# A head's normalisation statistic in the recurrent stage: from one product of ones to two rounded ones, issued a tile later

### What does this kernel compute?

```python
def rmsnorm(x, gain):
    xf = x.astype(jnp.float32)
    y = xf * lax.rsqrt(jnp.mean(xf * xf, axis=-1, keepdims=True) + EPS)
    return (y * gain.astype(jnp.float32)).astype(x.dtype)

def hgrn2_mixer(h, w_in, lower_bound, norm_gain, w_o):
    proj = h @ w_in                        # 1024 x 4096
    q, f, i, g = jnp.split(proj, 4, axis=-1)
    q = jax.nn.silu(q)
    forget = lb + (1.0 - lb) * jax.nn.sigmoid(f.astype(jnp.float32))
    log_f = jnp.log(forget)
    k = -jnp.expm1(log_f)
    ...
    o = hgrn2_chunk_scan(heads(q, HG_KEY_DIM), heads(k, HG_KEY_DIM),
                         heads(i, HG_VAL_DIM), heads(log_f, HG_KEY_DIM))
    ...
    o = rmsnorm(o, norm_gain).reshape(bsz, seq, D_MODEL)   # over the 128 values of each head
    o = o * jax.nn.sigmoid(g)
    return o @ w_o
```

### What was edited?

For the six heads whose output runs beside a projection, ScalarE writes two squares of the values, one rounded (fp32r) and one in float32, and GpSimd writes the difference of the two, after its differences for levels 0 to 2. The sum is then two fp32r products with a rounded matrix of ones, accumulated in one bank, in place of one float32 product. On TensorE they come behind the next projection tile and two more levels; ScalarE's Ln and Exp come behind the split of the fourth tile's weights, its high part of the output behind the copy of the turned keys; VectorE's factor and gate come behind the third tile's weight remainder, and the remainder of the output behind the two evacuations that follow. The high and low squares use the output buffers of the last head, which is written later. The two draining heads stay as they were. A semaphore of the set-up is merged into another to make room for the new one (left out below), and the ones matrix is rounded once at the start.

```diff
@@
         mod = sb("mod", [P, 2, MOD_TILES], F32)
         small = sb("small", [P, 32], F32)
         sml = sb("sml", [P, 64], F32)
-        sb("space", [P, 144], F32)
+        ones_r = sb("ones_r", [P, P], F32R)
+        sb("space", [P, 16], F32)
 
         x = sb("x", [P, KT, SEQ], F32)
         h_hi = sb("h_hi", [P, KT, SEQ], F32R)
@@
             split_hi(act, At(2))
             split_hi(act, At(3))
             rstd_act(act, 0)
+            act.wait_ge(mats_in_sem, 16)
+            act.activation(ones_r[:], mats[:, M_ONES], ACT.Copy)
             for n, src in enumerate((qn[0], kn[0])):
                 act.wait_ge(au_ready, n + 1)
                 act.activation(first_sq[n], src, ACT.Square).then_inc(att_unit.sq_ready, 1)
@@
         sd_b, st_h = scr2[:, 8], scr2[:, 9]
         eb_b, qr_b, kl_b, kt_b = *(scr2[:, i] for i in (11, 13, 14)), scr2[:, 15, 0:3 * P]
         h_ls, h_turn, h_unit = LogSig("h_ls", ls_b), Turn("h_v", ps_t), Unit("h_unit", M_ONES, P, hsq_b, hrstd_b)
-        hu_ready = ev("hu_ready")
+        hu_ready, hsq_low = ev("hu_ready"), ev("hsq_low")
+        hsq_hi, hsq_lo = a_hi0[:, HG_HEADS - 1], a_lo0[:, HG_HEADS - 1]
+
+        def hg_square_act(act, b):
+
+            if b.rep:
+                act.wait_ge(h_unit.stat_ready, b.v)
+            act.activation(hsq_hi, ps_o[:], ACT.Square)
+            act.activation(hsq_b, ps_o[:], ACT.Square).then_inc(h_unit.sq_ready, 1)
+
+        def hg_low_pool(pool, b):
+
+            pool.wait_ge(h_unit.sq_ready, b.of(1, 1))
+            nc.gpsimd.tensor_tensor(hsq_lo, hsq_b, hsq_hi.bitcast(F32), ALU.subtract).then_inc(hsq_low, 1)
+
+        def hg_stat_pe(pe, b):
+
+            if b.rep:
+                pe.wait_ge(h_unit.ln_done, b.v)
+            pe.wait_ge(h_unit.sq_ready, b.of(1, 1))
+            nc.tensor.matmul(ps_s[:], ones_r[:], hsq_hi, start=True, stop=False)
+            pe.wait_ge(hsq_low, b.of(1, 1))
+            nc.tensor.matmul(ps_s[:], ones_r[:], hsq_lo, start=False, stop=True).then_inc(h_unit.stat_ready, 1)
+
         hkf_ready, hk_ready, hb_ready, hc_ready = ev("hkf_ready"), ev("hk_ready"), ev("hb_ready"), ev("hc_ready")
         hdk_ready, hkp_ready = ev("hdk_ready"), ev("hkp_ready")
         hqe_ready, hq_ready, hsg_ready = ev("hqe_ready"), ev("hq_ready"), ev("hsg_ready")
@@
             if a:
                 for n in (0, 1, 2):
                     hg_level_pe(pe, a, n)
-            if b: h_unit.pe_stat(pe, b)
             if g: gemm(pe, t + 1, 1, h_rhs, ALL, True, True, None, (hu_ready, g.of(4)) if g.rep else None)
             if a:
                 for n in (3, 4):
                     hg_level_pe(pe, a, n)
+            if b: hg_stat_pe(pe, b)
             if g: gemm(pe, t + 2, 0, h_rhs, ALL, True, True, None, (hu_ready, g.of(4, 1)))
             if g: h_turn.pe(pe, g, u1_b, (hu_ready, g.of(4, 2)))
             if a: hg_key_turn_pe(pe, a)
@@
             if b:
                 act.wait_ge(hpv_ready, b.of(1, 1))
                 act.wait_ge(holo_ready, b.v)
-                h_unit.act_square(act, b, ps_o[:])
+                if g: hg_square_act(act, b)
+                else: h_unit.act_square(act, b, ps_o[:])
             if a: hg_e_act(act, a, 2)
             if g: split_hi(act, t + 2)
             if g and g.rep == 0: rstd_act(act, 2)
             if a and g: hg_e_act(act, a, 3)
             if a: hg_last_act(act, a, 3)
             if g: hg_front_act(act, g, 0)
-            if b: h_unit.act_rstd(act, b, hot_ready, b.v)
+            if b and not g: h_unit.act_rstd(act, b, hot_ready, b.v)
             if drain: split_hi(act, At(T_HG_O + 2))
             if drain: hg_e_act(act, a, 3)
             if g: hg_last_act(act, g, 0)
-            if b:
+            if b and not g:
                 act.wait_ge(hog_ready, b.of(1, 1))
                 act.activation(a_hi0[:, b.v], on_b, ACT.Copy).then_inc(hohi_ready, 1)
             if g: split_hi(act, t + 3)
+            if b and g: h_unit.act_rstd(act, b, hot_ready, b.v)
             if a: hg_e_act(act, a, 7)
             if a: hg_e_act(act, a, 4)
             if a: hg_e_act(act, a, 5)
@@
                 act.wait_ge(hkt_turned, a.of(1, 1))
                 act.wait_ge(hupd_ready, a.v)
                 act.activation(kt_b, ps_s[:, 0:3 * P], ACT.Copy).then_inc(hkt_ready, 1)
+            if b and g:
+                act.wait_ge(hog_ready, b.of(1, 1))
+                act.activation(a_hi0[:, b.v], on_b, ACT.Copy).then_inc(hohi_ready, 1)
             if g: split_hi(act, t + 4)
             if drain: split_hi(act, At(T_HG_O + 3))
             if a: hg_e_act(act, a, 6)
@@
                 mask = lvmask[:, N_MASKS - 1].unsqueeze(1).to_broadcast([P, ST, P])
                 nc.vector.copy_predicated(blocks(sd_b, P), mask, blocks(ps_z[0], P)).then_inc(hsel_done, 1)
 
+        def hg_out_dve(dve, b):
+
+            dve.wait_ge(h_unit.rstd_ready, b.of(1, 1))
+            dve.wait_ge(holo_ready, b.v)
+            nc.vector.scalar_tensor_tensor(ot_b, ps_o[:], vec("hgg"), hrstd_b, ALU.mult,
+                                           ALU.mult).then_inc(hot_ready, 1)
+            dve.wait_ge(hot_ready, b.of(1, 1))
+            dve.wait_ge(hsg_ready, b.of(1, 1))
+            for dst, *src in zip(natural(on_b), *(permuted(v) for v in (ot_b, sg[b.rep % 2]))):
+                ins = nc.vector.tensor_tensor(dst, *src, ALU.mult)
+            ins.then_inc(hog_ready, 1)
+
         def hg_dve(dve, g, a, b):
             drain = a and not g
             if a:
@@
                 hg_qk_dve(dve, a, 3)
             if g: split_lo_dve(dve, g.map(4, T_HG) + 2)
             if g: hg_front_dve(dve, g, 0, 1)
-            if b:
-                dve.wait_ge(h_unit.rstd_ready, b.of(1, 1))
-                dve.wait_ge(holo_ready, b.v)
-                nc.vector.scalar_tensor_tensor(ot_b, ps_o[:], vec("hgg"), hrstd_b, ALU.mult,
-                                               ALU.mult).then_inc(hot_ready, 1)
-                dve.wait_ge(hot_ready, b.of(1, 1))
-                dve.wait_ge(hsg_ready, b.of(1, 1))
-                for dst, *src in zip(natural(on_b), *(permuted(v) for v in (ot_b, sg[b.rep % 2]))):
-                    ins = nc.vector.tensor_tensor(dst, *src, ALU.mult)
-                ins.then_inc(hog_ready, 1)
+            if b and not g: hg_out_dve(dve, b)
             if drain:
                 hg_sel_dve(dve, a, 2)
                 hg_qk_dve(dve, a, 3)
-            if b:
+            if b and not g:
                 dve.wait_ge(hohi_ready, b.of(1, 1))
                 nc.vector.tensor_tensor(a_lo0[:, b.v], on_b, a_hi0[:, b.v].bitcast(F32),
                                         ALU.subtract).then_inc(holo_ready, 1)
@@
                 hg_qk_dve(dve, a, 5)
             if drain: split_lo_dve(dve, At(T_HG_O + 2))
             if g: split_lo_dve(dve, g.map(4, T_HG) + 3)
+            if b and g: hg_out_dve(dve, b)
             if a:
                 hg_qk_dve(dve, a, 7)
             if drain:
@@
                 hg_sums_dve(dve, g)
                 hg_front_dve(dve, g, 2, 0)
                 hg_front_dve(dve, g, 1, 1)
+            if b and g:
+                dve.wait_ge(hohi_ready, b.of(1, 1))
+                nc.vector.tensor_tensor(a_lo0[:, b.v], on_b, a_hi0[:, b.v].bitcast(F32),
+                                        ALU.subtract).then_inc(holo_ready, 1)
             if a:
                 hg_sel_dve(dve, a, 5)
                 hg_qk_dve(dve, a, 6)
@@
         def hg_pool(pool, g, a, b):
             for l in EXP_HG:
                 if a: hg_d_pool(pool, a, l)
+                if b and g and l == 2: hg_low_pool(pool, b)
 
 
 
```

More of the change, by code:

```diff
@@ L168, in build_program @@
         reset_ready = sem("reset_ready")
-        reset_c_ready = sem("reset_c_ready")
         vecs_in_sem, mats_in_sem, late_in = sem("vecs_in_sem"), sem("mats_in_sem"), sem("late_in")
@@ L2242, in b2_dve @@
                     dve.wait_ge(b_ls.ready, n.v + 1)
-                    dve.wait_ge(reset_c_ready, 2)
+                    dve.wait_ge(reset_ready, 4)
                     nc.vector.tensor_tensor_scan(gb_b[p], reset_c[:], gx_b[p], 0.0, ALU.mult, ALU.add).then_inc(gb_ready, 1)
@@ L2451, in _ @@
             nc.vector.memset(reset[:, 0:HALF:P], 0.0).then_inc(reset_ready, 1)
-            nc.vector.memset(reset_c[:], 1.0).then_inc(reset_c_ready, 1)
-            dve.wait_ge(reset_c_ready, 1)
-            nc.vector.memset(reset_c[:, 0:SEQ:CHUNK], 0.0).then_inc(reset_c_ready, 1)
+            nc.vector.memset(reset_c[:], 1.0).then_inc(reset_ready, 1)
+            dve.wait_ge(reset_ready, 3)
+            nc.vector.memset(reset_c[:, 0:SEQ:CHUNK], 0.0).then_inc(reset_ready, 1)
             nc.vector.memset(small[:, 0:1], EPS).then_inc(matr_ready, 1)
```

### Where does the old version spend its time?

The page is one execution under the profiler, slowest core; times in us unless marked ns, Lnnn a source line. Parts: engine busy times, 40 slices in busy tenths (PEclk is TensorE's granted clock), DMA queues, the critical chain, the costliest instruction groups (busy, mean ns, idle before and its releaser), DMA issues.

```text
span 1765.5 us, 28652 instructions
## 1 busy us (share of the span) xinstructions
PE 1750.1 (99%) x9800; PEld 1365.5 (77%) x9800; DVE 1043.6 (59%) x1638; ACT 882.6 (50%) x1346; POOL 912.6 (52%) x1087
## 2 busy tenths in 40 slices
PE   8999999999999999999999999999999999999999
PEld 5666778888888888787788888888777777777777
DVE  6777767621563379898776314643646565745462
ACT  6777754421343356667454323433466565565562
POOL 5444436665675534444266655766544436544343
PEclk9999999999999999999999999999999999999999
DMA  5121114432453322222244324432222212222212
GB/s 190 52 69 55 63 66 168 169 111 95 162 170 101 100 87 73 73 72 72 73 150 171 121 98 139 169 128 96 72 84 71 72 62 84 84 72 72 72 60 96
DMA packets 49636, 176.41 MB, mean 100 GB/s; under 512 B 5632, under 2 KB 5760, under 8 KB 49536
## 3 DMA queue, kind: packets, MB, share of 16 engines
q1 hardware_dynamic: 42192, 148.36, 25.5%
q10 hardware_dynamic: 7344, 26.74, 4.2%
HBM read 172.98 MB, written 2.10 MB: 99 GB/s over the span
## 4 chain that ended last, share of the span: by engine, by line
PE 92%; DVE 5%; ACT 2%; issue 1%; DMA 0%; POOL 0%; SPq 0%; DVEq 0%; ACTq 0%; POOLq 0%
PE ps_g L250 20%; PE ps_g L257 20%; PE ps_g L254 19%; PE ps_zt L250 7%; PE ps_zt L257 7%; PE ps_zt L254 7%; PE ps_s L2024 1%; PE ps_zt L530 1%; PE ps_s L423 1%; PE ps_zt L2079 1%; PE ps_o L549 1%; PE ps_zt L539 1%; PE ps_o L2097 1%; DVE scr L346 1%; PE ps_zt L1361 1%
## 5 line engine op out<-in xcount | busy, mean ns | idle before, releaser
L230 POOL TENSOR_TENSOR w_lo<-raw,w_hi 128x256 fp32r<-128x256 f32 x936 | 785.9, 870 | 698.5 <-ACT w_hi L222 683.4
L222 ACT ACTIVATE w_hi<-raw 128x1024 fp32r<-128x1024 f32 x272 | 286.8, 1054 | 329.6 <-PE ps_zt L257 243.2
L250 PE MATMUL ps_g<-h_hi,w_hi 128*128 128x512 f32 x1208 | 328.2, 407 | 0.1
L254 PE MATMUL ps_g<-h_lo,w_hi 128*128 128x512 f32 x1208 | 306.9, 390 | 0.0
L257 PE MATMUL ps_g<-h_hi,w_lo 128*128 128x512 f32 x1208 | 306.6, 390 | 0.0
L250 PEld LDWEIGHTS ps_g<-h_hi,w_hi 128*128 128x128 f32 x1208 | 221.0, 188 | 71.3 <-issue 27.6
L254 PEld LDWEIGHTS ps_g<-h_lo,w_hi 128*128 128x128 f32 x1208 | 226.8, 188 | 48.9 <-issue 0.2
L257 PEld LDWEIGHTS ps_g<-h_hi,w_lo 128*128 128x128 f32 x1208 | 226.6, 188 | 48.3 <-POOL w_lo L230 0.3
L367 DVE TENSOR_TENSOR scr<-ps_zt,scr 128x512 f32<-128x512 f32 x32 | 22.1, 692 | 251.7 <-PE ps_zt L257 251.7
L1205 ACT ACTIVATE scr<-ps_g 128x512 f32<-128x512 f32 x64 | 38.3, 598 | 187.2 <-PE ps_g L257 187.2
L250 PE MATMUL ps_zt<-a_hi,w_hi 128*128 128x512 f32 x512 | 126.4, 389 | 0.0
(11 more groups left out here) (251 smaller groups left out, 2383.8 us busy)
## 6 DMA issues: line engine op xcount, KB each, us to landing
raw<-weights SPq DMA_DIRECT2D x271, 512.0 KB, 3.5
scr<-ada_weights ACTq DMA_DIRECT2D x48, 512.0 KB, 4.4
x<-x_tiles SPq DMA_DIRECT2D x8, 256.0 KB, 5.6
y<-x SPq DMA_DIRECT2D x8, 256.0 KB, 3.0
scr<-csil_dram ACTq DMA_DIRECT2D x2, 512.0 KB, 5.1
lvmask<-level_masks SPq DMA_DIRECT2D x1, 960.0 KB, 9.0
raw<-weights ACTq DMA_DIRECT2D x1, 512.0 KB, 4.5
mats<-squares SPq DMA_DIRECT2D x1, 448.0 KB, 7.3
```

Of the source, the lines that this page charges most:

```text
L222: nc.scalar.activation(w_hi[:, t.rep % 2], raw[:, raw_slot(t)], ACT.Copy).then_inc(whi_ready, 1)
L230: ins = nc.gpsimd.tensor_tensor(w_lo[:, t.rep % 2, ks], raw[:, raw_slot(t), ks], w_hi[:, t.rep % 2, ks].bitcast(F32), ALU.subtract)
L250: nc.tensor.matmul(bank[:], w_hi[:, t.rep % 2, kk], rhs(k)[0], start=(first and n == 0), stop=False)
L254: nc.tensor.matmul(bank[:], w_hi[:, t.rep % 2, kk], rhs(k)[1], start=False, stop=False)
```

### What were the times without the change?

| what | value |
|---|---|
| time, median of 3 runs | 1767.52 us (1767.19 to 1767.68) |
| time of the profiled execution | 1767.3 us |
| its span in the trace | 1765.5 us |
| TensorE (PE) busy | 1750.1 us, 99% |
| VectorE (DVE) busy | 1043.6 us, 59% |
| ScalarE (ACT) busy | 882.6 us, 50% |
| GpSimd (POOL) busy | 912.6 us, 52% |
| chain that ended last | PE 92%, DVE 5%, ACT 2%, issue 1% |
| GpSimd's weight remainder, 128x256 (L230) | 936 times, mean 870 ns |

### Did it help?

The kernel now needs 1.4% more time.

The changed kernel takes 1792.21 us at the median of 4 runs (1791.29 to 1794.13), the kernel before 1767.44 us beside it: slower by 24.8 us, ratio 1.0138 (95% interval 1.0127 to 1.0150). The profiled execution has a span of 1789.5 us against 1765.5, 24.0 us more. The whole of it arises in the recurrent stage: its first level products start at 650.45 us (650.49 before), and the output projection behind it takes its last columns from 904.56 us on (880.55 before).

The account below looks back on a forecast made before the run. TensorE was taken to bound the recurrent stage. A net loss of 1.2 us a head plus 0.3 allowed for ScalarE and GpSimd, 6 x 1.5 = 9 us, gave 1776 us, range 1766 to 1783.

Parts of the forecast that it names:

- The mechanism: Recurrent stage, ahead of a head's last level: TensorE waits about 1.75 us for VectorE's later query product.
- the allowance for ScalarE and GpSimd: ScalarE's second square and GpSimd's remainder push the ScalarE chain later: 0.3 us a head, net of relieved contention.
- the moved work: VectorE's output factor, gate and remainder, 2.2 us, now lie between its wait for ScalarE and the last query product.
- relieved contention: An unsized saving, netted against the later ScalarE chain to give 0.3 us a head.
- the same 0.98 us: Slack between VectorE finishing its stretch at 755.56 us and TensorE beginning the last level at 756.54 us.
- the forecast's own sum: Per head: 2.2 us moved overruns 0.98 of slack by 1.2; TensorE 0.54 earlier, so about 1.75 of wait.
- TensorE's gain: Two rounded products replace one float32 product of ones: at most 0.54 us a head, 3.2 us in six.
- the delay recurs with each head: The next head's square follows TensorE's own progress, so the delay repeats: 6 x 1.5 = 9 us.
- The forecast's way to a faster kernel: VectorE starts its stretch earlier, the query product stays in time, only TensorE's gain remains: 1764.5 us; faster given 0.05.

### Why the direction was right and the size wrong

The forecast was 1776 us, 9 us slower, with a range of 1766 to 1783; the kernel took 1792.21 us, 24.8 us slower. The mechanism was the one forecast, TensorE waiting for a query product that VectorE delivers later. What failed were two sizes in the sum for that wait, the allowance for ScalarE and GpSimd (0.3 us a head, measured 0.94) and the moved work (2.2 us, measured 2.5), and a term that was left out, TensorE's clock behind the waits (6.4 us).

**The main cause is the place of the output's work in VectorE's list.** VectorE waits for ScalarE's exponential of level 4, then runs without a gap up to the query product of the last level, and in the kernel before TensorE reached that level 0.98 us behind the product. The change moved the factor, the gate and the remainder of the output from ahead of that wait, where they cost nothing, to behind it. TensorE then stood still for 2.82 to 2.96 us ahead of the last level in each of the six steps, right behind a projection tile that had run without a gap. Of the 3.4 us by which that product came later, counted from ScalarE's square of a head's values, 2.46 are VectorE's moved work and 0.94 a longer chain ahead of it. With the same arithmetic, but the factor and gate in VectorE's wait, the remainder behind the last query product and ScalarE's Ln and Exp one place earlier, the kernel took 1766.35 us against 1766.83 before (ratio 0.9999, 0.9989 to 1.0009): the whole loss went with the order. How it divides between VectorE's order and ScalarE's is read from rows; neither was put back alone.

**The moved work, forecast at 2.2 us, was 2.5.** Factor and gate took 1.45 us (forecast 1.54); the remainder, put at 0.7 us, took 1.09 in one step and about as much in the others. The Trainium skill (GPSIMD Engine Reference, 1. Specifications) says that GpSimd shares its SBUF interfaces with VectorE and that VectorE's instructions with two SBUF inputs contend with it. The trace fits this: VectorE's subtraction has a record of 0.69 us in the kernel before, while GpSimd was idle, and of 1.17 us in the changed kernel while GpSimd's ran at 0.63; in one step with the places of the change and the old arithmetic it has 0.68 while GpSimd's subtraction at the same moment has 1.17.

**The allowance for ScalarE and GpSimd was the most undersized term of the waits: 0.3 us a head forecast, 0.94 measured.** It was cut on the thought of relieved contention, which no row shows. The second square held ScalarE for 0.5 us, and GpSimd's remainder (1.30 us, forecast 1.7) stood ahead of a difference for which ScalarE then waited 0.66 us. From a head's first square to the level 4 product there were 12.73 us instead of 11.79. With the single square and the float32 product put back, at the new places, that chain was 11.47 us, the waits fell from 2.9 to an average of 1.5 us, and the kernel took 1778.21 us. So the places alone cost some 11 us (1778.21 less 1766.83) and the arithmetic added 13 on top, though it costs nothing where there is time to spare. The parts do not add up because they share the same 0.98 us, and because of the clock.

With these sizes the forecast's own sum comes out: 2.46 us moved, 0.94 of chain and 0.41 by which TensorE arrives earlier, less 0.98 to spare, is 2.83 us of wait a head, where 2.05 were forecast (1.75 and the 0.3 of the allowance) and 2.89 measured on average.

**The clock was left out altogether: 6.4 us.** A wait was priced at its own length. Behind four of the six waits TensorE's granted clock was at 0.51 to 0.63 over the next 3.5 us, that is mostly at 1.2 GHz in place of 2.4, and the work there took 1.6 us longer each time. Waits of about 3 us put by themselves into the kernel before cost 28.6 us of span for 21.0 us of waiting, and the clock fell behind five of those seven. The Trainium skill (TensorE: Matmul & The Clock Gate, HAM oscillation — how this bites in real kernels) describes this course for waits on transfers: TensorE idles, the clock falls back, and the next group of products starts at the low level. The trace agrees in nine of these thirteen waits, though they are shorter than most of the waits told of there.

**TensorE's gain was about right and too small to matter:** 0.41 us a head instead of at most 0.54. The two rounded products and the group behind them took 2.40 us where the float32 product and that group took 2.81. Six heads make 2.5 us, against 19.0 us of waits and 6.4 of clock; these leave 22.9 of the 24.0 us by which the span grew, and 1.1 us unassigned.

**That the delay recurs with each head was right.** The square that begins the chain follows TensorE's own value products, so a wait moves the whole next step along with it and the next one has it again: the six waits differ by 0.14 us at most. The forecast's way to a faster kernel, that VectorE starts its stretch earlier because ScalarE need not wait for the gate, was there but small: with the new places and the old arithmetic the level 4 product came 0.32 us sooner behind the square (11.47 against 11.79). The arithmetic of the change put 1.26 us on the same chain.

### What carries over to other kernels?

Before moving work later in an engine's list, find the next wait of that engine: work that fits into the wait is free, the same work behind it delays all that follows up to the next wait, and what counts is how much time there is to spare at the product that the busiest engine reads. Add up all that lengthens the same chain, on every engine in it, against that one amount; a part that costs nothing alone can cost its full length beside another. Price a wait of TensorE of 2 to 3 us with what its clock may lose behind it, here 1.6 us in ten of fifteen cases.

### What did the runs show of the hardware that was not expected?

The clock fell behind some waits and not behind others of the same length: behind 2.88 us but not behind 2.90, behind 2.05 but not behind 2.07, behind five of seven of 2.67 to 3.29 us. It did not fall behind four waits of 0.81 to 1.50 us. A wait of 1.91 us in the attention stage stands in all five profiles; behind it the granted clock was 0.50 at 46 to 48 us in one of them and 1.00 in the other four. What decides it for a single wait, no row here shows.

A float32 product with 512 columns stands in the records as two, and cost some 0.86 us (2.81 less the 1.95 us that the same group takes behind level products, 743.82 to 745.77 in the kernel before); two fp32r products of that size cost 0.45 us (2.40 less 1.95).
